# Power and weight tables of a state-space block: computed by GpSimd instead of VectorE

## The chip, the cores and the metric

The kernel runs on all 8 cores of one Trainium2 chip. The cores don't exchange data: each computes 128 of the 1024 output tokens and, for the recurrence, everything that its tokens depend on. The time is that of the slowest core, in microseconds. Most executions of one kernel agree within 0.3%.

## The reference

One layer of a diffusion backbone, d_model 2048, with 1024 latent tokens on a 16 by 64 grid behind 256 context tokens:

```
shift, scale, gate = silu(c) @ ada_w + ada_b      # the same with c_ctx for the context
h    = rmsnorm(x) * (1 + scale) + shift           # hc: the context, likewise
proj = h @ in_w                                   # u_pool (1024), u_ssm (1024), z (2048)
pool = box means of u_pool over windows 2, 4, 8, 16, minus the token, times pool_w, times pool_scale
hs   = forward and backward scan of  s <- a_bar * s + b_bar * u_ssm     (64 groups x 64 complex states)
y    = gelu(Re(C hs) + D u_ssm);  ssm = (y @ glu_w)[first] * sigmoid((y @ glu_w)[second])
out  = final_rmsnorm(x + gate * (concat(pool, ssm) * silu(z)) @ out_w)
```

a_bar = exp(lambda * dt) is complex and constant over tokens. The kernel uses that: it takes tokens in sub-chunks of L = 8 and chunks of 128 tokens (OC = 16 sub-chunks), and needs powers of a_bar: those of a sub-chunk, `AS` (a_bar to the powers 0, 8, 16, ... 120 and 128), and those of a chunk, `AP` (powers 0, 128, ... 1024), masked and picked for each core into the slot weights `W9`. These two tables are what the change is about. They depend on lambda and dt alone.

## The kernel before

The work is written out by hand for each engine's queue, with semaphores between them. Five stages follow one another: sums of squares of x and the raw parameters (0 to about 48 us); the modulation together with the first part of the projection (48 to 234 us); the rest of the state-space projection beside the pooling sums (to about 430 us); the recurrence with the weights of z, gate and pool in between; the last two products and the final norm.

The change lies in the second stage. It has four blocks, b = 0 to 3. In each block:

- SyncE keeps a ring of four `ada_buf` tiles of 512 KB filled (L305). TensorE multiplies 16 of them (L491), in four bursts of four tiles. From block 1 on it does behind each burst the projection steps of one row group k of the previous block (`u_steps1(k)`, lines L458 to L460, one k of 16: 8 x 3 matmuls), which wait for `h_ready` of that k. Then it turns the block's modulation (L506), for which `ada_row` is copied (L738, L1064).
- VectorE adds the bias (`mod`, L1074), which releases `mod_evicted` and with it TensorE's next block. For each of the four k of the block it does `y_scale` (L1081, L1082: x_in times gmul times the inverse norm) and, after ScalarE has written the high part of h (L743, L744), `h_low` (L1087, L1088), which gives `h_ready`. For every second k it also makes the low part of a weight tile, `w_lo` (L1057). All of these but `mod` read two tensors in SBUF.
- GpSimd only issues DMAs here: the weight tiles `w_raw` 0 to 7 (`w1_load`, L1380), two buffers, tile j behind `w_lo` j - 2.

VectorE makes the tables at the end of two blocks. Behind block 0 stands `sub_chunk_powers()` (L1027 to L1036), behind block 1 `slot_weights()` (L1040 to L1051). It then raises `tables_ready`. GpSimd waits for that behind w_raw 3, and stores AS (two DMAs, L1397) and W9_first (one, L1398) to DRAM scratch; only then does it issue w_raw 4 and 5. The stored tables are read back at about 430 us.

The tables lie in SBUF where h will be written: ptmp, pk and W9_first in the rows of k = 8 to 11, AS and AP in those of k = 12 to 14. So VectorE waits at the head of block 2, before `mod`, until all three stores have landed:

```
                if b == 2:
                    dve.wait_ge(sm("tables_stored"), 16 * 3)
                dve.wait_ge(sm("mod_done"), b + 1)
```

Of the kernel before, what the change touches and what calls it, by code (L numbers as in the profile page):

```python
# [22 lines left out]
SG, SH, SN = 64, 16, 64  # L23
KT = D // 128
L = 8
NC = TOK // L
OC = OWN // L
NSLOT = TOK // OWN
NPAST = NSLOT - 1
NCTX = TC // OWN  # L30
NOTH = NCORES - 1
# [19 lines left out]
def hybrid_block(nc, a, out):  # L51
# [4 lines left out]
    ALU, ACT, AX = mybir.AluOpType, mybir.ActivationFunctionType, mybir.AxisListType  # L56
    es = ExitStack()
    with es:
# [7 lines left out]
        as_scr, w9_scr = scratch("as_scr", [128, OC, 2, SG]), scratch("w9_scr", [128, NPAST, 2, SG])  # L66
# [22 lines left out]
        pw = con("pw", [128, L + 1, 2, SG])  # L89
# [9 lines left out]
        omask = con("omask", [128, NOTH])  # L99
        csel = con("csel", [128, NCTX, NPAST])  # L100
# [22 lines left out]
        def in_row(k):  # L123
            return region(hi_row(k), hi_row(k) + TOK * 4)
# [12 lines left out]
        ptmp = [in_row(8 + i)(f"ptmp{i}", [128, L, 2, SG]) for i in range(2)]  # L137
        pk = in_row(10)("pk", [128, L, 2, SG])

        AS = [in_row(12 + i)(f"AS{i}", [128, OC // 2 + 1, 2, SG]) for i in range(2)]  # L140
        AP = in_row(14)("AP", [128, NPAST, 2, SG])
        W9_first = in_row(11)("W9_first", [128, NPAST, 2, SG])


# [85 lines left out]
        def sm(name):  # L230
            if name not in S:
                S[name] = es.enter_context(nc.semaphore(name))
            return S[name]
# [661 lines left out]
        def _(dve):  # L895
# [3 lines left out]
            def link(ins):  # L899

                count[0] += 1
                ins.then_inc(sm("dve_chain"), 1)
                dve.wait_ge(sm("dve_chain"), count[0])
# [87 lines left out]
            def powers(table, count_, tmp):  # L991

                m = 1
                while m < count_:
                    n = min(m, count_ - m)
                    src = table[:, 1:n + 1, :, :]
                    link(TT(tmp[0][:, 0:n, :, :], src, table[:, m:m + 1, 0:1, :].broadcast_to([128, n, 2, SG]), ALU.mult))
                    link(TT(tmp[1][:, 0:n, :, :], src, table[:, m:m + 1, 1:2, :].broadcast_to([128, n, 2, SG]), ALU.mult))
                    link(TT(table[:, m + 1:m + n + 1, 0, :], tmp[0][:, 0:n, 0, :], tmp[1][:, 0:n, 1, :], ALU.subtract))
                    link(TT(table[:, m + 1:m + n + 1, 1, :], tmp[0][:, 0:n, 1, :], tmp[1][:, 0:n, 0, :], ALU.add))  # L1000
                    m += n
# [4 lines left out]
            for rows, way in ((slice(0, 64), slice(L - 1, None, -1)), (slice(64, 128), slice(0, L))):  # L1006
                src = pw[rows, way, :, :]
                TT(ptmp[0][rows, :, :, :], src, kr[rows], ALU.mult)
                link(TT(ptmp[1][rows, :, :, :], src, ki[rows], ALU.mult))
            link(TT(pk[:, :, 0, :], ptmp[0][:, :, 0, :], ptmp[1][:, :, 1, :], ALU.subtract))  # L1010
            TT(pk[:, :, 1, :], ptmp[0][:, :, 1, :], ptmp[1][:, :, 0, :], ALU.add).then_inc(sm("pk_ready"), 1)
            for r in range(4):
                dve.wait_ge(sm("pT_done"), r + 1)
                dve.tensor_copy(pT[r // 2][:, 2 * (r % 2):2 * (r % 2) + 2, :, :].rearrange("p t ri n -> p (t ri n)"), ps[0:SG, 5 + r % 2, :]) \
# [5 lines left out]
            link(TS(v, ps[:, 0, 0:TOK // 4], 1.0 / D, EPS, ALU.mult, ALU.add))  # L1020
            rsqrt(r, v, t)
            dve.sem_inc(sm("rstd_ready"), 1)

            def sub_chunk_powers():

                half = OC // 2
                dve.tensor_copy(AS[0][:, 0, :, :], pw[:, 0, :, :])  # L1027
                link(dve.tensor_copy(AS[0][:, 1, :, :], pw[:, L, :, :]))
                powers(AS[0], half, ptmp)
                link(dve.tensor_copy(AS[1][:, 0, :, :], AS[0][:, half, :, :]))  # L1030
                t, n = [x[:, 0:half, :, :] for x in ptmp], half
                for ri in range(2):
                    e = TT(t[ri], AS[0][:, 1:, :, :], AS[1][:, 0:1, ri:ri + 1, :].broadcast_to([128, n, 2, SG]), ALU.mult)
                link(e)
                TT(AS[1][:, 1:, 0, :], t[0][:, :, 0, :], t[1][:, :, 1, :], ALU.subtract)
                link(TT(AS[1][:, 1:, 1, :], t[0][:, :, 1, :], t[1][:, :, 0, :], ALU.add))  # L1036

            def slot_weights():

                dve.tensor_copy(AP[:, 0, :, :], pw[:, 0, :, :])  # L1040
                link(dve.tensor_copy(AP[:, 1, :, :], AS[1][:, OC // 2, :, :]))
                powers(AP, NPAST - 1, ptmp)

                for k in range(NOTH):
                    for rows, p in ((slice(0, 64), NOTH - 1 - k), (slice(64, 128), k)):
                        e = TS(W9_first[rows, NCTX + k, :, :], AP[rows, p, :, :], omask[rows, k:k + 1], None, ALU.mult)
                link(e)
                for s in range(NCTX):
                    link(TS(W9_first[:, s, :, :], AP[:, 0, :, :], csel[:, s, 0:1], None, ALU.mult))
                    for p in range(1, NPAST):  # L1050
                        link(STT(W9_first[:, s, :, :], AP[:, p, :, :], csel[:, s, p:p + 1], W9_first[:, s, :, :], ALU.mult, ALU.add))  # L1051
                dve.sem_inc(sm("tables_ready"), 1)


            def w_lo(t, raw, hi, lo):
                dve.wait_ge(sm("w_hi_ready"), t + 1)
# [4 lines left out]
            for b in range(4):  # L1061
                dve.wait_ge(sm("ada_used"), KT * (b + 1))
                for q in range(2, 4):
                    dve.tensor_copy(ada_row[32 * q:32 * q + 2, :], ps[32 * q:32 * q + 2, 7, ADA]).then_inc(sm("ada_row_ready"), 1)  # L1064
                if b == 1:
                    dve.wait_ge(sm("p_stored"), 16 * 2 * GQ)
# [3 lines that stand above are left out]
                cols = ps[:, 7, 0:16].rearrange("p (r s q v) -> p s q r v", r=2, s=2, q=2)  # L1070
                for s in range(2):
                    for q in range(2):
                        ks = slice(4 * b + 2 * q, 4 * b + 2 * q + 2)
                        e = TT(mod[:, s, ks, :], cols[:, s, q, :, :], adab[:, s, ks].unsqueeze(2).broadcast_to([128, 2, 2]), ALU.add)  # L1074
                link(e)
                ks = slice(4 * b, 4 * b + 4)
                dve.sem_inc(sm("mod_evicted"), 1)
                link(STT(gmul[:, ks, :], mod[:, 0, ks, :], 1.0, ng[:, ks].unsqueeze(2).broadcast_to([128, 4, 2]), ALU.add, ALU.mult))

                def y_scale(k):  # L1080
                    STT(x_in[:, 2 * k + 1, 0:TC], x_in[:, 2 * k + 1, 0:TC], gmul[:, k, 1:2], rstd_bc[:, 0:TC], ALU.mult, ALU.mult)  # L1081
                    STT(x_in[:, 2 * k + 1, TC:], x_in[:, 2 * k + 1, TC:], gmul[:, k, 0:1], rstd_bc[:, TC:], ALU.mult, ALU.mult).then_inc(sm("y_scaled"), 1)  # L1082

                def h_low(k):
                    dve.wait_ge(sm("h_hi_ready"), k + 1)
                    hi = h2[:, 2 * k, :].bitcast(f32)
                    STT(h2[:, 2 * k + 1, 0:TC], x_in[:, 2 * k + 1, 0:TC], mod[:, 1, k, 1:2], hi[:, 0:TC], ALU.add, ALU.subtract)  # L1087
                    STT(h2[:, 2 * k + 1, TC:], x_in[:, 2 * k + 1, TC:], mod[:, 1, k, 0:1], hi[:, TC:], ALU.add, ALU.subtract) \  # L1088
                        .then_inc(sm("h_ready"), 1)

                y_scale(4 * b)
                for k in range(4 * b, 4 * b + 4):
                    if k % 2 == 0:
                        w_lo(k // 2, w_raw1, w_hi1, w_lo1)
                    if k < 4 * b + 3:
                        y_scale(k + 1)
                    h_low(k)

                if b == 0:
                    sub_chunk_powers()  # L1100
                if b == 1:
                    slot_weights()


            def vertical(i, between):
# [256 lines left out]
        def _(gp):  # L1362
            TT = gp.tensor_tensor
            count = [0]

            def link(ins):

                count[0] += 1
                ins.then_inc(sm("gp_chain"), 1)
                gp.wait_ge(sm("gp_chain"), count[0])  # L1370
# [3 lines left out]
            gp.affine_select(out=ident[:, :], in_=ident[:, :], compare_op=ALU.not_equal, fill=1.0, base=0,  # L1374
                             pattern=[[-1, 128]], channel_multiplier=1).then_inc(sm("ident_ready"), 1)

            def w1_load(j):
                if j >= 2:
                    gp.wait_ge(sm("w_lo_ready"), j - 1)
                gp.dma_start(w_raw1[j % 2][:, :, :], a["w_ssm1"][j]).then_inc(sm(f"w1_loaded{j % 2}"), 16)  # L1380
# [7 lines left out]
                    gp.dma_start(p_scr[:, L // 2 * i:L // 2 * (i + 1), :, g, :].rearrange("q t ri n -> q (t ri) n"),  # L1388
                                 pT[i][g::GQ, :, :, :].rearrange("p t ri n -> p (t ri) n")).then_inc(sm("p_stored"), 16)

            for j in range(2, 8):
                w1_load(j)
                if j == 3:

                    gp.wait_ge(sm("tables_ready"), 1)
                    for i in range(2):
                        gp.dma_start(as_scr[:, OC // 2 * i:OC // 2 * (i + 1), :, :], AS[i][:, 0:OC // 2, :, :]).then_inc(sm("tables_stored"), 16)  # L1397
                    gp.dma_start(w9_scr, W9_first[:, :, :, :]).then_inc(sm("tables_stored"), 16)  # L1398


            gp.wait_ge(sm("w_used"), 8)
# [175 lines left out]
```

## Time and profile before

| | before |
|---|---|
| median of 3 runs | 928.91 us (925.49 to 930.24) |
| profiled execution, slowest core (core 6): span | 929.4 us |
| spans of the eight cores | 909.0 to 929.4 us |
| TensorE / VectorE / GpSimd busy | 72% / 61% / 33% |

The span runs from the first to the last instruction of a core. Times in a timeline are microseconds from the start of that core's span; PE is TensorE's matmuls, DVE VectorE, ACT ScalarE, POOL GpSimd, SPq the queue of SyncE. The number in square brackets at the end of a row is the idle time of the engine before it, and behind the arrow stands what ended that idle time. The program's buffer numbers are left out, so W9_first and w9_scr read W_first and w_scr.

### The profile page before, as it was taken

The numbers are of one execution on the slowest core, as the hardware profiler recorded it, in microseconds if no ns is written. First come the engines' busy times: TensorE is split into PE (matmuls) and PEld (weight loads), VectorE is DVE, ScalarE is ACT, GpSimd is POOL, SyncE is SP. The second block draws the span as 40 slices with busy tenths as digits, with TensorE's granted clock in tenths as the row PEclk, the third lists the DMA queues.
The fourth block names the chain that finished last, engine by engine and source line by source line (L and its number), as shares of the span: only waits on it lengthen the run. The fifth ranks groups of instructions, "written<-read, shape, count | busy, mean of one in ns | idle before, by whom it ended". The sixth has DMA issues, their size and how long they took to land.

```text
span 929.4 us, 10285 instructions; the slowest of 8 cores (909.0 to 929.4 us)
## 1 busy us (share of the span) xinstructions
PE 671.8 (72%) x3872; PEld 443.6 (48%) x3872; DVE 565.7 (61%) x923; ACT 127.9 (14%) x223; POOL 305.7 (33%) x438
## 2 busy tenths in 40 slices
PE   1566986678797879795145668965856596898995
PEld 0022554457676758684022326632545485483442
DVE  4636584615798998941654596479849886800014
ACT  2603120312211101100000000110001011101011
POOL 0010001000245544446554475463744594100000
PEclk9975998698898999897677777877868788878998
DMA  8979767650512123168789878978988954765991
GB/s 246 328 223 270 240 201 241 221 191 23 133 55 85 46 75 91 50 130 242 161 189 217 230 221 219 194 229 216 280 222 201 222 185 111 226 202 172 286 336 45
DMA packets 93707, 173.25 MB, mean 186 GB/s; under 512 B 26709, under 2 KB 54357, under 8 KB 93145
## 3 DMA queue, kind: packets, MB, share of 16 engines
q1 hardware_dynamic: 59178, 151.03, 57.3%
q10 hardware_dynamic: 32000, 12.07, 6.2%
q0 software_dynamic: 2480, 9.50, 2.8%
q8 instruction: 30, 0.49, 0.2%
q14 instruction: 19, 0.16, 0.1%
HBM read 155.20 MB, written 13.17 MB: 181 GB/s over the span
## 4 chain that ended last, share of the span: by engine, by line
PE 37%; DMA 31%; DVE 23%; SPq 4%; issue 3%; ACT 1%; POOL 1%; ACTq 1%; DVEq 0%; POOLq 0%
DMA w<-in_w_z 7%; DMA w<-in_ada_gate 6%; DMA ada_buf<-in_ada_mod 5%; PE ps L611 5%; PE ps L561 4%; DMA X<-u_scr 4%; PE ps L624 4%; DMA x_in<-in_xT 3%; PE ps L601 3%; PE ps L458 3%; DVE v_run L1116 3%; PE ps L459 3%; PE ps L460 3%; DVE pad L1126 2%; DVE v_run L1121 2%
## 5 line engine op out<-in xcount | busy, mean ns | idle before, releaser
L458 PE MATMUL ps<-h,w_hi 128*128 128x512 f32 (+1 forms) x384 | 147.8, 385 | 44.7 <-DVE w_lo L1057 30.2
L459 PE MATMUL ps<-h,w_hi 128*128 128x512 f32 (+1 forms) x384 | 144.6, 377 | 0.0
L460 PE MATMUL ps<-h,w_lo 128*128 128x512 f32 (+1 forms) x384 | 143.4, 374 | 0.0
L561 PE MATMUL ps<-w,h_own 128*128 128x512 f32 x128 | 75.2, 737 | 57.0 <-DMA w<-in_w_z 56.9
L458 PEld LDWEIGHTS ps<-h,w_hi 128*128 128x128 f32 x384 | 78.2, 204 | 65.5 <-issue 25.0
L459 PEld LDWEIGHTS ps<-h,w_hi 128*128 128x128 f32 x384 | 78.2, 204 | 11.6
L460 PEld LDWEIGHTS ps<-h,w_lo 128*128 128x128 f32 x384 | 77.4, 202 | 12.6
L1474 POOL TENSOR_TENSOR TG<-BT,PT 128x512 f32<-128x512 f32 x32 | 43.3, 1354 | 100.2 <-DMA BT<-in_b_rows 97.8
L561 PEld LDWEIGHTS ps<-w,h_own 128*128 128x128 f32 x128 | 29.0, 240 | 96.9 <-DMA w<-in_w_z 63.2
L624 PE MATMUL ps<-X,E 128*128 128x160 f32 x256 | 48.0, 352 | 37.1 <-DMA X<-u_scr 18.6
L624 PEld LDWEIGHTS ps<-X,E 128*128 128x128 f32 x256 | 45.5, 233 | 47.7 <-issue 27.7
L491 PE MATMUL ps<-ada_buf,cs 128*2 128x256 f32 x512 | 41.9, 451 | 27.3 <-DMA ada_buf<-in_ada_mod 14.7
L1249 DVE TENSOR_TENSOR TV<-ps,WT 128x1280 f32<-128x1280 f32 x16 | 23.8, 1490 | 56.5 <-PE ps L624 56.1
L813 ACT ACTIVATE strip<-ps 16x240 f32<-16x240 f32 x64 | 23.1, 362 | 226.1 <-PE ps L639 195.9
L611 PE MATMUL ps<-w,brT 128*128 128x512 f32 x96 | 47.7, 658 | 3.3 <-DMA w<-in_out_w 3.3
L549 PE MATMUL ps<-w,cs 128*1 128x512 f32 x128 | 27.4, 696 | 30.4 <-DMA w<-in_ada_gate 30.4
L1259 DVE TENSOR_REDUCE sred<-TV 128x80 f32<-128x1280 f32 x32 | 46.1, 1480 | 2.3
L1475 POOL TENSOR_TENSOR TG<-BT,PT 128x512 f32<-128x512 f32 x32 | 47.0, 1468 | 0.0
L731 ACT ACTIVATE w_hi<-w_raw 128x512 fp32r<-128x512 f32 (+1 forms) x32 | 21.7, 682 | 164.4 <-PE ps L460 144.4
L1057 DVE TENSOR_TENSOR w_lo<-w_raw,w_hi 128x512 fp32r<-128x512 f32 (+1 forms) x32 | 27.5, 861 | 23.5 <-ACT w_hi L731 22.1
L433 PE MATMUL ps<-sq,ones 128*32 128x320 f32 x128 | 19.5, 741 | 28.7 <-ACT sq L717 28.7
L573 PE MATMUL ps<-w,dif 128*128 128x256 f32 x128 | 33.7, 424 | 8.2 <-DMA w<-in_w_pool 8.2
(243 smaller groups left out, 1150.1 us busy)
## 6 DMA issues: line engine op xcount, KB each, us to landing
ada_buf<-in_ada_mod SPq DMA_DIRECT2D x64, 512.0 KB, 6.9
w<-in_w_z SPq DMA_DIRECT2D x32, 512.0 KB, 8.4
w<-in_ada_gate SPq DMA_DIRECT2D x32, 512.0 KB, 13.1
w<-in_out_w SPq DMA_DIRECT2D x32, 512.0 KB, 13.1
x_in<-in_xT SPq DMA_DIRECT2D x8, 1280.0 KB, 19.4
PT<-p_scr SPq DMA_DIRECT2D x16, 512.0 KB
BT<-in_b_rows SPq DMA_DIRECT2D x16, 512.0 KB
w<-in_w_pool SPq DMA_DIRECT2D x16, 512.0 KB, 11.6
```

The costliest lines, as they stand in the source:

```text
L458: pe.matmul(dst, wh, ah, start=start, stop=False, skip_group_check=True)
L459: pe.matmul(dst, wh, al, start=False, stop=False, skip_group_check=True)
L460: return pe.matmul(dst, wl, ah, start=False, stop=stop, skip_group_check=True)
L491: mm = pe.matmul(ps[32 * q:32 * q + 2, 7, ADA], cs[:, k, :], ada_buf[n % 4][:, q, :], start=k == 0, stop=k == KT - 1)
L561: mm = pe.matmul(ps[:, 7, :], h_own[k // 8][:, k % 8, :], w[:, NB * kk:NB * (kk + 1)], start=k == 0, stop=k == KT - 1)
L573: mm = pe.matmul(ps[:, 6 + pool_group(i) // 2, PGW * (i % 2):PGW * (i % 2 + 1)], dif[i % 2][:, k, :], w[:, PGW * kk:PGW * (kk + 1)], start ...
L601: mm = pe.matmul(ps[:, 4 + n, :], yT[:, i, :], w[:, NB * n:NB * (n + 1)], start=False, stop=i == 7)
L611: mm = pe.matmul(ps[:, n, :], brT[:, i, :], w[:, NB * n:NB * (n + 1)], start=i == 0, stop=False)
L624: mm = pe.matmul(ps[:, g, NC * ri:NC * (ri + 1)], E[:, q % 2, g, ri, :], X[:, s, g, :], start=True, stop=True)
L1259: e = dve.tensor_reduce(sred[:, i, :, :].rearrange("p g s -> p (g s)"), t.rearrange("p g s c -> p (g s) c"), AX.X, ALU.add)
L1474: TT(t0, bt, pt[:, 0:1, :].broadcast_to([128, 2, GQ * 64]), ALU.mult)
L1475: link(TT(t1, bt, pt[:, 1:2, :].broadcast_to([128, 2, GQ * 64]), ALU.mult))
```

## The change

Both tables are made by GpSimd. The functions keep their arithmetic except the selection at the end: a broadcast multiply for each half of the partitions in place of 14 scaled copies, and for each of the two context slots one multiply of all nine powers by their selectors and four adds, in place of one scaled copy and eight multiply-adds on VectorE. `chosen`, a new tile for that, lies in the row of pk. GpSimd starts behind its fourth weight load (w_raw 3), stores AS as soon as it is there, then computes and stores W9_first, and issues w_raw 4 to 7 after that. VectorE's wait for `tables_stored` at block 2 stays.

```diff
             link(TT(pk[:, :, 0, :], ptmp[0][:, :, 0, :], ptmp[1][:, :, 1, :], ALU.subtract))
-            TT(pk[:, :, 1, :], ptmp[0][:, :, 1, :], ptmp[1][:, :, 0, :], ALU.add).then_inc(sm("pk_ready"), 1)
+            link(TT(pk[:, :, 1, :], ptmp[0][:, :, 1, :], ptmp[1][:, :, 0, :], ALU.add))
+            dve.sem_inc(sm("pk_ready"), 1)
...
-                if b == 0:
-                    sub_chunk_powers()
-                if b == 1:
-                    slot_weights()
...
+            def powers(table, count_, tmp):
+
+                m = 1
+                while m < count_:
+                    n = min(m, count_ - m)
+                    src = table[:, 1:n + 1, :, :]
+                    TT(tmp[0][:, 0:n, :, :], src, table[:, m:m + 1, 0:1, :].broadcast_to([128, n, 2, SG]), ALU.mult)
+                    link(TT(tmp[1][:, 0:n, :, :], src, table[:, m:m + 1, 1:2, :].broadcast_to([128, n, 2, SG]), ALU.mult))
+                    TT(table[:, m + 1:m + n + 1, 0, :], tmp[0][:, 0:n, 0, :], tmp[1][:, 0:n, 1, :], ALU.subtract)
+                    link(TT(table[:, m + 1:m + n + 1, 1, :], tmp[0][:, 0:n, 1, :], tmp[1][:, 0:n, 0, :], ALU.add))
+                    m += n
+
+            def sub_chunk_powers():
+
+                half = OC // 2
+                gp.tensor_copy(AS[0][:, 0, :, :], pw[:, 0, :, :])
+                link(gp.tensor_copy(AS[0][:, 1, :, :], pw[:, L, :, :]))
+                powers(AS[0], half, ptmp)
+                link(gp.tensor_copy(AS[1][:, 0, :, :], AS[0][:, half, :, :]))
+                t, n = [x[:, 0:half, :, :] for x in ptmp], half
+                for ri in range(2):
+                    e = TT(t[ri], AS[0][:, 1:, :, :], AS[1][:, 0:1, ri:ri + 1, :].broadcast_to([128, n, 2, SG]), ALU.mult)
+                link(e)
+                TT(AS[1][:, 1:, 0, :], t[0][:, :, 0, :], t[1][:, :, 1, :], ALU.subtract)
+                link(TT(AS[1][:, 1:, 1, :], t[0][:, :, 1, :], t[1][:, :, 0, :], ALU.add))
+
+            def slot_weights():
+
+                gp.tensor_copy(AP[:, 0, :, :], pw[:, 0, :, :])
+                link(gp.tensor_copy(AP[:, 1, :, :], AS[1][:, OC // 2, :, :]))
+                powers(AP, NPAST - 1, ptmp)
+                gp.wait_ge(sm("small_loaded"), 16 * 6)
+                for rows, way in ((slice(0, 64), slice(NOTH - 1, None, -1)), (slice(64, 128), slice(0, NOTH))):
+                    e = TT(W9_first[rows, NCTX:, :, :], AP[rows, way, :, :],
+                           omask[rows, :].unsqueeze(2).unsqueeze(3).broadcast_to([64, NOTH, 2, SG]), ALU.mult)
+                link(e)
+                for s in range(NCTX):
+                    link(TT(chosen[:, :, :, :], AP[:, :, :, :], csel[:, s, :].unsqueeze(2).unsqueeze(3).broadcast_to([128, NPAST, 2, SG]), ALU.mult))
+                    link(TT(chosen[:, 0:4, :, :], chosen[:, 0:4, :, :], chosen[:, 4:8, :, :], ALU.add))
+                    link(TT(chosen[:, 0:2, :, :], chosen[:, 0:2, :, :], chosen[:, 2:4, :, :], ALU.add))
+                    link(TT(chosen[:, 0, :, :], chosen[:, 0, :, :], chosen[:, 1, :, :], ALU.add))
+                    link(TT(W9_first[:, s, :, :], chosen[:, 0, :, :], chosen[:, NPAST - 1, :, :], ALU.add))
...
-            for j in range(2, 8):
+            for j in range(2, 4):
                 w1_load(j)
-                if j == 3:
-
-                    gp.wait_ge(sm("tables_ready"), 1)
-                    for i in range(2):
-                        gp.dma_start(as_scr[:, OC // 2 * i:OC // 2 * (i + 1), :, :], AS[i][:, 0:OC // 2, :, :]).then_inc(sm("tables_stored"), 16)
-                    gp.dma_start(w9_scr, W9_first[:, :, :, :]).then_inc(sm("tables_stored"), 16)
+
+            gp.wait_ge(sm("pk_ready"), 1)
+            gp.wait_ge(sm("pT_evicted"), 4)
+            sub_chunk_powers()
+            for i in range(2):
+                gp.dma_start(as_scr[:, OC // 2 * i:OC // 2 * (i + 1), :, :], AS[i][:, 0:OC // 2, :, :]).then_inc(sm("tables_stored"), 16)
+            slot_weights()
+            gp.dma_start(w9_scr, W9_first[:, :, :, :]).then_inc(sm("tables_stored"), 16)
+
+            for j in range(4, 8):
+                w1_load(j)
```

## Rows read from the trace of the kernel before

**Rows 1.** Cores: span and mean granted clock of each core.

```profile
core 0: 923.2 us, clock 0.834
...
core 3: 922.4 us, clock 0.838
...
core 6: 929.4 us, clock 0.836
```

**Rows 2.** Chain that ended last, 119 to 206 us: start, length, what.

```profile
152.13 15.80 DMA w_scr<-W_first
```

**Rows 3.** Timeline of VectorE, core 6, blocks 0 to 2: start, length, instruction.

```profile
96.77 0.22 DVE L1027 COPY AS<-pw 128x128 f32<-128x128 f32 x1
...
118.90 0.37 DVE L1074 TENSOR_TENSOR mod<-ps,adab 128x4 f32<-128x4 f32 x4 [4.52 <-PE ps L506]
...
124.08 1.28 DVE L1088 SCALAR_TENSOR_TENSOR h<-x_in,mod,h 128x1024 fp32r<-128x1024 f32 x1
...
134.22 0.22 DVE L1040 COPY AP<-pw 128x128 f32<-128x128 f32 x1
...
151.90 0.88 DVE L1064 COPY ada_row<-ps 2x256 f32<-2x256 f32 x2 [1.19 <-PE ps L491]
167.96 0.37 DVE L1074 TENSOR_TENSOR mod<-ps,adab 128x4 f32<-128x4 f32 x4 [15.17 <-DMA w_scr<-W_first]
```

**Rows 4.** Timeline of TensorE, core 6, block 2 and head of block 3.

```profile
125.41 0.75 PE L458 MATMUL ps<-h,w_hi 128*128 128x512 f32 x1 [3.78 <-DVE h L1088]
...
132.04 1.91 PE L491 MATMUL ps<-ada_buf,cs 128*2 128x256 f32 x32
...
142.97 1.03 PE L491 MATMUL ps<-ada_buf,cs 128*2 128x256 f32 x8 [0.84 <-DMA ada_buf<-in_ada_mod]
...
156.74 0.51 PE L506 MATMUL ps<-ident,ada_row 128*128 128x8 f32 x4
168.53 3.60 PE L491 MATMUL ps<-ada_buf,cs 128*2 128x256 f32 x32 [11.27 <-DVEq L1077]
```

**Rows 5.** Timeline of VectorE, core 0, head of block 2.

```profile
161.46 0.37 DVE L1074 TENSOR_TENSOR mod<-ps,adab 128x4 f32<-128x4 f32 x4 [9.07 <-DMA w_scr<-W_first]
```

**Rows 6.** Timeline of VectorE, core 3, head of block 2.

```profile
165.08 0.37 DVE L1074 TENSOR_TENSOR mod<-ps,adab 128x4 f32<-128x4 f32 x4 [12.57 <-DMA w_scr<-W_first]
```

**Rows 7.** Timeline of GpSimd, core 6: its fourth weight load, and a lone multiply.

```profile
92.26 0.56 POOL L1380 DMA_DIRECT2D w_raw<-in_w_ssm  x1 [6.67 <-DVE w_lo L1057]
...
408.31 2.39 POOL L1436 TENSOR_TENSOR pdif<-pdif,inv_bc 128x1024 f32<-128x1024 f32 x1
```

**Rows 8.** Timeline, core 6, 430 to 475 us: GpSimd and VectorE.

```profile
436.86 1.26 POOL L1474 TENSOR_TENSOR TG<-BT,PT 128x512 f32<-128x512 f32 x1 [3.01 <-DMA BT<-in_b_rows]
...
446.76 1.49 DVE L1249 TENSOR_TENSOR TV<-ps,WT 128x1280 f32<-128x1280 f32 x1
447.16 0.72 POOL L1478 TENSOR_TENSOR E<-TG 128x256 f32<-128x256 f32 x1
448.06 0.40 POOL L1486 TENSOR_TENSOR tb<-bq,kap 128x128 f32<-128x128 f32 x1 [0.18 <-POOL E L1478]
```

**Rows 9.** Timeline, core 6, 268 to 284 us: VectorE alone, then beside GpSimd.

```profile
275.24 0.49 DVE L1116 SCALAR_TENSOR_TENSOR v_alt<-h,rmask,v_run 128x256 f32<-128x256 f32 x1
...
277.40 0.65 POOL L1427 TENSOR_TENSOR hz<-hz 128x276 f32<-128x276 f32 x1
277.51 0.82 DVE L1121 SCALAR_TENSOR_TENSOR v_run<-h,rmask,v_run 128x256 f32<-128x256 f32 x1
...
281.17 2.40 POOL L1436 TENSOR_TENSOR pdif<-pdif,inv_bc 128x1024 f32<-128x1024 f32 x1
281.29 2.82 DVE L1057 TENSOR_TENSOR w_lo<-w_raw,w_hi 128x512 fp32r<-128x512 f32 x1
```

**Rows 10.** Windows, core 6: the last columns are PE clock, DMA share, GB/s.

```profile
134.00:152.00 18.00, 15.67 (x113) 10.01 (x114) 15.54 (x48) 0.10 (x1) 0.93 (x2) 0.91 0.78 234
152.00:168.00 16.00, 5.25 (x28) 4.38 (x27) 0.80 (x3) 0.65 (x2) 1.73 (x4) 0.74 0.86 281
```

More of the change, by code:

```diff
@@ L141, in hybrid_block @@
         AP = in_row(14)("AP", [128, NPAST, 2, SG])
+        chosen = in_row(10)("chosen", [128, NPAST, 2, SG])
         W9_first = in_row(11)("W9_first", [128, NPAST, 2, SG])
@@ L1022, in _ @@
             dve.sem_inc(sm("rstd_ready"), 1)
[L1024 to L1052, printed above, removed]
             def w_lo(t, raw, hi, lo):
```

## The prediction

> **What bounds the kernel now.** I read the spans of the cores first. The slowest is core 6; cores 0 and 3 follow 6 to 7 us behind [rows 1], and the result is the largest of the eight, so a change has to be summed on more than one core. The profiled span of core 6 is 929.4 us, 0.5 above the median of the runs, 928.91; I add differences to the median.
>
> The chain of waits goes, near the change, through 15.8 us of the store of W9_first, to 167.9 us [rows 2]. The timeline of VectorE shows what that does: at the head of block 2 it sits idle for 15.17 us before `mod`, where the head of block 1 costs 4.52 [rows 3]. The stall is the difference, 10.65 us, and TensorE has it too: 11.27 us idle before the first burst of block 3 [rows 4]. On core 0 the same difference is 9.07 - 4.52 = 4.55 us [rows 5], on core 3 12.57 - 4.52 = 8.05 [rows 6]. That is all that the change can win there: VectorE's own table work is hidden. The second part starts at 134.22, behind the last h of the block, and ends in time for the next `ada_row`, which finds VectorE idle for 1.19 us, waiting for TensorE [rows 3]. The first part, from 96.77 [rows 3], lies behind the last h of block 0, before TensorE has got to it. So taking the instructions off VectorE saves nothing by itself; what counts is when the last store lands.
>
> TensorE is the clock of this stage: burst, wait for h, four k of projection. It already waits 3.78 us for the first h of block 1's rows [rows 4].
>
> **Removed.** The stall at block 2: up to 10.65, 4.55 and 8.05 us on cores 6, 0 and 3, if the stores land before TensorE has turned block 2's modulation, at 157.25 [rows 4].
>
> **Added on GpSimd.** Prices of lone instructions: 1024 elements a partition 2.39 us [rows 7], 512 1.26, 256 0.72, 128 and less 0.40 at most [rows 8]. From 512 to 1024 it is 1.13/512 = 2.2 ns an element; 1152 elements are then 2.67, 896 are 2.11.
> - Powers of one table: multiplies 2 x (0.40 + 0.72 + 1.26), adds 2 x (0.40 + 0.40 + 0.72) = 7.8 us.
> - `sub_chunk_powers`: 7.8 + three copies 1.2 + 2 x 2.39 + 2 x 1.26 = 16.3 us.
> - Stores of AS: two issues at 0.56, that of a load [rows 7], 1.1 us.
> - `slot_weights`: two copies 0.8 + 7.8 + masks 2 x 2.11 + two slots of 2.67 + 1.26 + 0.72 + 2 x 0.40 = 10.9; together 23.7 us.
>
> It starts at 92.8, behind the fourth load [rows 7]. VectorE is still at block 0's h until 96.77 [rows 3], which costs GpSimd some 2 us by the mechanism below; then VectorE is free. The first part ends near 111, its stores are issued by 112.3, the powers of AP end near 120.5. At that moment block 1 starts on VectorE (118.90 [rows 3]), and GpSimd has about 15 us left.
>
> **The collision.** VectorE beside GpSimd: an instruction on two SBUF tensors of 256 elements takes 0.49 alone, 0.82 while a GpSimd instruction of 0.65 runs; a `w_lo` that meets GpSimd's 2.40 us multiply takes 2.82 and ends only when that has ended [rows 9]. In that stretch they alternate, one for one. With one operand in PSUM (1.49 for 1280 elements, at VectorE's usual pace) there is no such delay while GpSimd's 0.72 and 0.40 run at their price [rows 8]. All of VectorE's instructions up to the first h of a block but `mod` and the `ada_row` copies read two SBUF tensors. There are seven: y_scale x2, w_lo, y_scale x2, h_low x2; they end at 125.36 [rows 3], and TensorE starts on them at 125.41 [rows 4].
>
> In seven turns GpSimd does about the last two adds of AP (0.72 each), the two masks (2.11 each), then 2.67, 1.26 and 0.72: 10.3 us. Each meeting overlaps a little: 0.49 + 0.65 against the 0.82 seen gives 0.3 us, smaller where neither has a gap before it. Bounds: 10.3 - 7 x 0.35 = 7.9 and 10.3. I take 0.17 a meeting: **9.1 us** later for the first h of block 2's matmuls. It matters little whether GpSimd is some microseconds earlier or later: the seven turns before and after have similar sums. The second h comes 7 us behind the first (two VectorE turns of 256 and two of 1024 elements, 3.2 us, and GpSimd's 0.40, 0.40, 2.67, 1.26, less overlap); TensorE needs 132.04 - 125.41 = 6.6 and 1.9 for one k and one burst [rows 4], so only the first is on the path.
>
> The Trainium skill says of this (SBUF — State Buffer, section Who interferes with whom) that a VectorE instruction with two SBUF inputs contends with a GpSimd instruction that reads SBUF, and that the pair is an exclusive lock for the whole instruction. The rows above agree in kind. By its letter nothing overlaps, and the sum would be 10.3 instead of 9.1, 1.2 us more.
>
> **Moved DMAs.** The AS stores (two of 512 KB) go out at 112, behind TensorE's last burst of block 1, and fight with tiles of a burst behind which TensorE waits for h anyway: nothing, at worst 1 us. GpSimd finishes: 15 us left at 120.5, and in front of its twelve instructions as many of VectorE's, at some 0.8 us (seven take 5.7) less the overlaps, so 8 more, about **144**. Then W9_first's store (576 KB), w_raw 4 and 5 (384 KB each). With the landing time of before, 15.8, the store is there at 160, and TensorE will turn block 2 at 157.25 + 9.1 = 166.3: the wait is gone. w_raw 4 stands behind the stores as before, and they go out earlier than 152.13. w_raw 6 and 7 have their own waits and stay.
>
> But these 1.38 MB now meet the refill of `ada_buf`. Before, four tiles (2.1 MB) took from the burst at 132.04 to the last at 142.97, with TensorE already waiting for them [rows 4]; the window of that stretch moved 234 GB/s at a DMA share of 0.78, the next, full of stores, 281 [rows 10]. Shifted by 9.1, the refill has some 1.5 MB left when the stores start; 2.9 MB at 281 are 10.3 us, ending near 154.3 instead of 152.1. Cost: 2.2, say **2.5 us**, between 0 (they fit in the free share) and 5 (1.38 MB at 281, all in front).
>
> The clock: TensorE now idles longer before block 2's first k, and shorter before block 3. The granted clock was 0.91 and 0.74 in the two windows [rows 10]; the cold start moves, it doesn't vanish. Nothing, +-1.
>
> The linked `pk_ready` adds one wait of a tenth on VectorE in the first stage, where TensorE's transposes of pk stand behind half of block 0's products: nothing.
>
> **The sum.** Core 6: -10.65 + 9.1 + 2.5 = +1.0, span 930.4. Core 0: -4.55 + 11.6 = +7.0, 930.2. Core 3: -8.05 + 11.6 = +3.5, 925.9. Slowest 930.4; on the median of the runs 929.9. The kernel becomes more even and no faster. Later stages start from this one's end, so I pass the shift on whole.
>
> **Rivals.**
> 1. *The stall goes and nothing pays for it.* VectorE slips in between GpSimd's instructions, or h has slack. For it: where both instructions are short, VectorE's 0.49 grows only to 0.82, by half of GpSimd's 0.65. Against: GpSimd's instructions here are longer, the 2.40 one of rows 9 held `w_lo` to its end, and TensorE waits for exactly this h. Core 6 to 918.8, core 0 to 918.7: **918.5**. Halfway, with half of the collision on the path, core 0 sets 923.2 - 4.55 + 4.6 + 1 = 924.3: 924.
> 2. *Slower: the collision at its full price and the stores on top.* One mechanism: GpSimd's tables under VectorE's block 1. Meetings without overlap (10.3), the 1.38 MB in front of the refill (5), a colder clock behind the long idle (1): 16.3, less 10.65: +5.7, **934.6**; core 0 +11.8, 935.0. It decides from 15.3 us on (+4.65 on core 6). It is also where it ends if GpSimd's strided and broadcast shapes cost a third more than the rows: tables done near 157, the store landed at 173 instead of 166.
> 3. *The tables still gate block 2.* As the last: with everything else at my values and landing at 168 or later, the stall only moves. Same time, 929 to 932; part of my own case.
>
> **How the numbers follow.** A measurement of this kernel tells 0.5%, 4.6 us, from no change. My case (926 to 933.5) has 0.53, nearly all of it same; rival 1 in full 0.11, halfway 0.14, half of that faster by the bound; rival 2 0.22. Faster 0.18, same 0.58, slower 0.24. The range for 8 in 10: the halfway case below, rival 2 in above: 922 to 935.5.
>
> **What would show it.** In VectorE's timeline of the changed kernel, the instructions from y_scale of block 1 on should grow (the 1024-element ones from 1.28 to 2 to 4 us), the first h should come 8 to 10 us later against `mod`, and TensorE's idle time before its first L458 of block 2 grow from 3.8 to about 13 us. `mod` of block 2 should then wait for TensorE, not for a store. GpSimd's last table instruction should end near 144; if at 135, it met nobody. The last tile of the second burst should land 2 us later against the burst. Wrong if h_low of block 1 ends near 125 as before (rival 1), or if `mod` of block 2 names the store again (rival 2 or 3).

## The result and the profile after

The changed kernel takes 942.83 us, median of 4 runs (940.25 to 948.86), against 929.58 (925.49 to 931.36) for the kernel before in the same comparison: ratio 1.016, 95% interval 1.0118 to 1.0203. The prediction was 929.9 with a range up to 935.5, "same" at 0.58. The kernel is slower, and the time lies outside the range. Measured again later with more runs, the ratio is 1.0127 (1.0083 to 1.0172). In some executions the cores of a die show a lower granted clock, or the time lies over 1.5% above the fastest of the same kernel; the medians of times count all executions, the ratios and the means over cores leave these out, so a ratio and the quotient of two medians can differ.

The profiled execution after has a time of 940.25 us; its slowest core is core 2. The view of the cores, to be read beside [rows 1]:

```profile
core 2: 938.4 us, clock 0.832
...
core 6: 916.2 us, clock 0.845
```

It is another core than before. On all eight the first h of block 1 comes late. In the kernel before (core 6) the two instructions behind block 1's `mod` were these:

```profile
119.42 0.17 DVE L1078 SCALAR_TENSOR_TENSOR gmul<-mod,ng 128x8 f32<-128x8 f32 x1 [0.15 <-DVE mod L1074]
119.62 0.48 DVE L1081 SCALAR_TENSOR_TENSOR x_in<-x_in,gmul,rstd_bc 128x256 f32<-128x256 f32 x1
```

VectorE's timeline of core 2 in the changed kernel, start, length and instruction, from block 1's `mod` (L1045, before L1074) to the first complete h (L1059, before L1088):

```profile
120.07 0.37 DVE L1045 TENSOR_TENSOR mod<-ps,adab 128x4 f32<-128x4 f32 x4 [4.58 <-PE ps L507]
120.59 1.29 DVE L1049 SCALAR_TENSOR_TENSOR gmul<-mod,ng 128x8 f32<-128x8 f32 x1 [0.15 <-DVE mod L1045]
121.92 2.41 DVE L1052 SCALAR_TENSOR_TENSOR x_in<-x_in,gmul,rstd_bc 128x256 f32<-128x256 f32 x1
124.25 2.28 DVE L1053 SCALAR_TENSOR_TENSOR x_in<-x_in,gmul,rstd_bc 128x1024 f32<-128x1024 f32 x1
126.46 1.48 DVE L1028 TENSOR_TENSOR w_lo<-w_raw,w_hi 128x768 fp32r<-128x768 f32 x1
127.86 0.67 DVE L1052 SCALAR_TENSOR_TENSOR x_in<-x_in,gmul,rstd_bc 128x256 f32<-128x256 f32 x1
128.45 1.47 DVE L1053 SCALAR_TENSOR_TENSOR x_in<-x_in,gmul,rstd_bc 128x1024 f32<-128x1024 f32 x1
129.84 2.33 DVE L1058 SCALAR_TENSOR_TENSOR h<-x_in,mod,h 128x256 fp32r<-128x256 f32 x1
132.09 2.28 DVE L1059 SCALAR_TENSOR_TENSOR h<-x_in,mod,h 128x1024 fp32r<-128x1024 f32 x1
```

GpSimd at the same time:

```profile
118.44 3.41 POOL L1377 TENSOR_TENSOR W_first<-AP,omask 64x896 f32<-64x896 f32 x2
121.93 2.11 POOL L1381 TENSOR_TENSOR chosen<-AP,csel 128x1152 f32<-128x1152 f32 x1
124.12 1.33 POOL L1382 TENSOR_TENSOR chosen<-chosen 128x512 f32<-128x512 f32 x1
125.53 1.59 POOL L1383 TENSOR_TENSOR chosen<-chosen 128x256 f32<-128x256 f32 x1
127.19 1.05 POOL L1384 TENSOR_TENSOR chosen<-chosen 128x128 f32<-128x128 f32 x1
...
128.92 2.97 POOL L1381 TENSOR_TENSOR chosen<-AP,csel 128x1152 f32<-128x1152 f32 x1
```

The lines show the two engines taking turns. The y_scale of 256 elements, 0.48 us before, begins at 121.92 and lasts 2.41, as long as GpSimd's 2.11 from 121.93 and a little more; GpSimd's add of 256 elements, 0.72 before [rows 8], lasts 1.59 while the y_scale of 1024 elements finishes. Even gmul, 8 elements in a partition, takes 1.29 where it took 0.17, and ends with GpSimd's masks. Each engine waits out the other's instruction.

TensorE sees it as a late h, and then as a slow refill (bursts of L492, before L491):

```profile
134.43 0.80 PE L459 MATMUL ps<-h,w_hi 128*128 128x512 f32 x1 [7.58 <-DVE h L1059]
140.98 1.91 PE L492 MATMUL ps<-ada_buf,cs 128*2 128x256 f32 x32
149.05 0.61 PE L492 MATMUL ps<-ada_buf,cs 128*2 128x256 f32 x8 [1.08 <-DMA ada_buf<-in_ada_mod]
150.59 0.61 PE L492 MATMUL ps<-ada_buf,cs 128*2 128x256 f32 x8 [0.93 <-DMA ada_buf<-in_ada_mod]
151.83 1.03 PE L492 MATMUL ps<-ada_buf,cs 128*2 128x256 f32 x8 [0.62 <-DMA ada_buf<-in_ada_mod]
153.18 1.03 PE L492 MATMUL ps<-ada_buf,cs 128*2 128x256 f32 x8 [0.32 <-DMA ada_buf<-in_ada_mod]
...
167.85 0.51 PE L507 MATMUL ps<-ident,ada_row 128*128 128x8 f32 x4
```

The last four tiles are waited for, one by one, where before two were (the last of them in [rows 4]). The last comes 12.2 us behind the start of the burst, against 10.9 before. The stall on the stores is gone. Block 2's `mod` waits for TensorE and comes 0.1 us behind the turn:

```profile
168.47 0.37 DVE L1045 TENSOR_TENSOR mod<-ps,adab 128x4 f32<-128x4 f32 x4 [4.58 <-PE ps L507]
```

One core proves little here, so I read the same four marks on all eight cores of each profile. Means over the eight cores, in us, from block 1's `mod` to the first matmul on its h, from there to the end of block 2's turn (the matmuls of L506, now L507, that turn its modulation), from there to block 2's `mod`, and then to block 3's:

| kernel | mod to h | h to turn | turn to mod 2 | mod 2 to mod 3 |
|---|---|---|---|---|
| before | 6.5 | 32.0 | 6.5 | 37.2 |
| before, second profile (e10) | 6.5 | 32.1 | 6.1 | 37.8 |
| after | 14.4 | 36.3 | 0.1 | 38.1 |
| after, second profile (e6) | 14.3 | 35.6 | 0.1 | 38.0 |
| e1 masks after h | 8.7 | 30.6 | 1.6 | 39.3 |
| e2 memsets | 7.7 | 35.7 | 0.1 | 37.1 |
| e7 stores out | 14.2 | 34.7 | 0.1 | 37.5 |
| e4 AS stored early | 6.5 | 30.8 | 3.3 | 38.0 |
| e5 VectorE, split | 6.5 | 32.9 | 0.1 | 37.5 |
| e8 the same, loads first | 6.6 | 31.0 | 0.1 | 37.2 |
| e11 = e8 again | 6.5 | 32.9 | 0.1 | 37.7 |
| e9 = e5 + reads | 15.1 | 35.6 | 0.1 | 37.1 |

One profile's mean of "h to turn" moves by up to 2 us between two profiles of one kernel (e8 and e11), the first and third columns by less than 0.5. In the block the change costs +7.9, +4.3 and -6.4: +5.8; by the second profiles +7.8, +3.5 and -6.0: +5.3.

The table is counted from block 1's `mod`, and so it hides what comes before. On the mean core that mark stands at 115.6 to 117.9 us of the span in the first seven rows and at 119.4 to 122.2 in the last five. In those five VectorE makes the tables and AS goes out at 100 to 107 us; the kernel before stores it at 145 to 151, the kernels with GpSimd's tables at 105 to 113. e4 differs from the kernel before in this alone and has the latest mark, 122.2, in an execution that its ratio leaves out (935.1 us); the four others are 2.4 to 4.2 us behind the two profiles before. That the early store is what delays block 1 is the likely reading; one pair of profiles per kernel doesn't show more.

### The profile page after: what moved, and what is told of

Read it like the earlier page. It is cut to its first block, busy times and chain, and to the rows that moved or that the text cites. A ratio compares the mean times of both kernels' runs of the same rounds, so it can differ in the third digit from the quotient of the medians.

```text
span 938.4 us, 10266 instructions; the slowest of 8 cores (915.2 to 938.4 us)
## 1 busy us (share of the span) xinstructions
PE 677.2 (72%) x3872; PEld 446.3 (48%) x3872; DVE 546.0 (58%) x858; ACT 127.9 (14%) x223; POOL 347.0 (37%) x483
## 4 chain that ended last, share of the span: by engine, by line
PE 35%; DMA 28%; DVE 23%; SPq 6%; ACTq 3%; issue 3%; ACT 1%; POOL 1%; DVEq 0%; POOLq 0%
DMA ada_buf<-in_ada_mod 7%; DMA w<-in_w_z 6%; DMA w<-in_ada_gate 5%; PE ps L562 4%; PE ps L459 4%; PE ps L612 4%; PE ps L460 3%; PE ps L602 3%; PE ps L461 3%; DVE v_run L1083 3%; DVE v_run L1088 3%; DMA X<-u_scr 3%; DVE pad L1093 2%; PE ps L625 2%; DVE w_lo L1028 2%
## 5 line engine op out<-in xcount | busy, mean ns | idle before, releaser
L459 PE MATMUL ps<-h,w_hi 128*128 128x512 f32 (+1 forms) x384 | 149.7, 390 | 45.8 <-DVE w_lo L1028 29.6
L460 PE MATMUL ps<-h,w_hi 128*128 128x512 f32 (+1 forms) x384 | 146.1, 380 | 0.0
L459 PEld LDWEIGHTS ps<-h,w_hi 128*128 128x128 f32 x384 | 79.0, 206 | 68.0 <-issue 23.2
L460 PEld LDWEIGHTS ps<-h,w_hi 128*128 128x128 f32 x384 | 79.3, 206 | 11.4
L492 PE MATMUL ps<-ada_buf,cs 128*2 128x256 f32 x512 | 42.7, 449 | 25.8 <-DMA ada_buf<-in_ada_mod 24.3
L1028 DVE TENSOR_TENSOR w_lo<-w_raw,w_hi 128x512 fp32r<-128x512 f32 (+1 forms) x32 | 30.2, 947 | 19.7 <-ACT w_hi L732 18.2
L1035 DVE COPY ada_row<-ps 2x256 f32<-2x256 f32 x8 | 3.4, 426 | 65.0 <-PE ps L492 64.9
```

The lines of the kernel that those rows point to most:

```text
L459: pe.matmul(dst, wh, ah, start=start, stop=False, skip_group_check=True)
L460: pe.matmul(dst, wh, al, start=False, stop=False, skip_group_check=True)
L492: mm = pe.matmul(ps[32 * q:32 * q + 2, 7, ADA], cs[:, k, :], ada_buf[n % 4][:, q, :], start=k == 0, stop=k == KT - 1)
L1028: TT(lo[t % 2][:, :, :], raw[t % 2][:, :, :], hi[t % 2][:, :, :].bitcast(f32), ALU.subtract).then_inc(sm("w_lo_ready"), 1)
```

## The experiments

Each was run on one chip with its group and with the kernel before beside it. The groups are e1, e2 and e4; e5 to e8; e9 to e11.

**e1: GpSimd's masks and selections wait for block 1's h.**

```diff
                 gp.wait_ge(sm("small_loaded"), 16 * 6)
+                gp.wait_ge(sm("h_ready"), 8)
```

> The changed kernel, but GpSimd waits for all h of block 1 before the masks and selections (the 15 us of its work that lay under VectorE's block 1). Port theory: the first h of block 2's matmuls comes 6.5 us behind mod again instead of 14.3; GpSimd then ends near 150, W9_first's store lands at 158 to 166, so a stall of 0 to 8 us may come back at block 2; 930 to 937 us. Rival, the loss sits in the DMAs that were moved and not in VectorE: they are only later here, 942 or more.

931.82 us, the kernel before 936.26, ratio 0.9974 (0.9941 to 1.0007): equal to before, and the loss of the change is gone by one wait. The wait moves two things, though: GpSimd's reads, and with them the store and the loads behind them, so "h to turn" is short again too (30.6 us), and a stall of 1.6 us is back. e2 tells the two apart. GpSimd's last adds for AP still met VectorE, hence 8.7 us and not 6.5. Its work by itself, on core 4:

```profile
133.60 3.42 POOL L1378 TENSOR_TENSOR W_first<-AP,omask 64x896 f32<-64x896 f32 x2 [13.12 <-DVE h L1059]
...
140.65 0.73 POOL L1384 TENSOR_TENSOR chosen<-chosen 128x256 f32<-128x256 f32 x1
```

The 256-element add is 0.73 here and 1.59 under VectorE's block.

**e2: memsets in the place of the masks and selections.**

```diff
-                for rows, way in (...): e = TT(W9_first[...], AP[...], omask[...], ALU.mult)
...
+                for _ in range(13):
+                    link(gp.memset(chosen[:, :, :, :], 0.0))
+                link(gp.memset(W9_first[:, :, :, :], 0.0))
```

> The changed kernel with the masks and selections left out (W9_first is filled with zeros) and memsets of about the same total time, 15 us, in their place: GpSimd stays as busy at the same time, its DMAs stay where they are, but it reads nothing from SBUF. Theory of the shared read port: VectorE's first h comes 6.5 to 7 us behind mod, 8 us off the changed kernel's 943: 933 to 937 us. Rival, any GpSimd activity slows VectorE: h stays at 14 us, 943 us.

931.86 us, before 936.26, ratio 0.9966 (0.9932 to 1.0001). GpSimd is as busy, its store and loads go out at the same time, and only the reads are gone. Core 3, GpSimd's row and three of VectorE's:

```profile
122.30 14.45 POOL L1377 MEMSET chosen<- 128x1152 f32 x13
```

```profile
124.51 1.27 DVE L1053 SCALAR_TENSOR_TENSOR x_in<-x_in,gmul,rstd_bc 128x1024 f32<-128x1024 f32 x1
125.71 0.47 DVE L1058 SCALAR_TENSOR_TENSOR h<-x_in,mod,h 128x256 fp32r<-128x256 f32 x1
126.10 1.27 DVE L1059 SCALAR_TENSOR_TENSOR h<-x_in,mod,h 128x1024 fp32r<-128x1024 f32 x1
```

VectorE runs at its own pace, 1.27 and 0.47, through 14 us of GpSimd's writes. It takes GpSimd's reads to hold it up. The Trainium skill (SBUF — State Buffer, section Who interferes with whom) says that a VectorE instruction with two SBUF inputs contends with a GpSimd instruction that reads SBUF and not with one that only writes it; both halves agree with this kernel's rows, 2.28 against 1.27 us.

"h to turn" stays long, 35.7 us: that part of the loss is not GpSimd's reads. In the kernel before the stall stood in its place: "h to turn" and stall together are 38.5 us there and 35.9 here.

**e6: the changed kernel again**, without an edit, for the size of the loss.

> The changed kernel, unchanged, on the chip of this group. So far it was 943 against 930 in four runs each, but the mean over its cores moved by 7 us, not 13, and on the chip of the first experiments the kernel before has a slowest core at 933.4 us. If the loss of the stages seen in the traces (+7.9 on the first h, +4.3 to the turn, -6.4 of stall) is all, it is 6 to 8 us above the kernel before, ratio 1.007. If there is more, as the first measurement says, 1.012 to 1.016.

948.2 us, before 933.94, ratio 1.0127 (1.0083 to 1.0172): there is more than the block. The mean over the eight cores is 927.9 us against 919.8, +8.1. The time, which is that of the slowest core, is 944.4 against 932.8 in the mean of the same executions, +11.6 (their medians: 945.7 and 932.3, +13.4).

**e7: the table stores cut to 1/8 and 1/9** of their size; the scratch is filled from a weight tensor behind the pads' memsets.

```diff
-    gp.dma_start(as_scr[:, OC // 2 * i:OC // 2 * (i + 1), :, :], AS[i][:, 0:OC // 2, :, :])...
+    gp.dma_start(as_scr[:, OC // 2 * i:OC // 2 * i + 1, :, :], AS[i][:, 0:1, :, :])...
...
-            gp.dma_start(w9_scr, W9_first[:, :, :, :]).then_inc(sm("tables_stored"), 16)
+            gp.dma_start(w9_scr[:, 0:1, :, :], W9_first[:, 0:1, :, :]).then_inc(sm("tables_stored"), 16)
```

> The changed kernel with the table stores cut to 1/8 and 1/9 of their size, and the scratch filled instead from a weight tensor after the pads are cleared (the stored tables are left out; the same bytes are written, 100 us later). Stores theory: the refill of ada_buf in block 2 loses 0.6 of its 1.4 MB of company, so the interval from the first matmul on h to the turn goes from 36.3 us to 33 to 34, and the time falls 2 to 4 us against the changed kernel. Rival, the whole collision is with the two weight loads, or the refill is slow by itself: 36 us and no change.

937.15 us, before 933.94, ratio 1.0042 (1.0004 to 1.0081). The interval "h to turn" is 34.7 us, 0.9 to 1.7 less than with the stores, in the direction expected (33 to 34) and below what a single profile can tell. The mean over cores is 924.6, 3.3 less than e6: 4.8 of its 8.1 us remain, with the late h, 14.2 us here as well. The time falls further, by 8 us where 2 to 4 were expected; two thirds of the loss (1.0127 to 1.0042) go with the stores. So on the slowest core the stores weigh more than on the mean one, and why is open. A first form of this run (e3) has no time: it left 87.5% of the scratch for AS unwritten and so not finite.

**e4: the kernel before, AS stored early.** VectorE raises a semaphore behind block 0's part, and GpSimd waits for that before the AS stores.

```diff
                 if b == 0:
                     sub_chunk_powers()
+                    dve.sem_inc(sm("powers_ready"), 1)
...
-                    gp.wait_ge(sm("tables_ready"), 1)
+                    gp.wait_ge(sm("powers_ready"), 1)
                     for i in range(2): ...
+                    gp.wait_ge(sm("tables_ready"), 1)
```

> The kernel before, VectorE making the tables, but AS is stored as soon as it is there (behind block 0) instead of together with W9_first. If the stall at block 2 is made of bytes, three stores and two loads landing together, it shrinks from 2.5 to 10.7 us to about 0 to 4: 924 to 926 us. If it is the latency of one store behind the end of the table work, nothing changes: 929.5 us.

933.53 us, before 936.26, ratio 0.9961 (0.9912 to 1.001). The stall goes from 6.5 to 3.3 us on the mean core: the two AS stores made about half of it. Block 1's `mod` is later by 5 to 6 us in this profile, as said below the table, so part of this may only have moved. The mean over cores is 915.6, 3.9 below before; on the time the interval holds no change, and the 924 to 926 us expected were missed.

**e5: the tables on VectorE, split.** As e4; the powers of AP are made behind block 0 as well (`chunk_powers()`), and the masks and selections take the change's compact form, on VectorE behind block 1.

```diff
                 if b == 0:
                     sub_chunk_powers()
                     dve.sem_inc(sm("powers_ready"), 1)
+                    chunk_powers()
                 if b == 1:
                     slot_weights()          # masks and selections alone
```

> The kernel before, VectorE making the tables, in three edits: AS stored early, the powers of AP made behind block 0 as well (14.5 us of work in a gap of 16.7), and the masks and selections in the compact form of the change, some 7 us, behind block 1. No read port is shared, no first h is late (6.5 us), W9_first's store goes out 9 us earlier than before: the stall (6.5 us on the mean core) should be gone, the refill costs some 2 to 4 us more. 925 to 929 us, ratio 0.994 to 0.998. If the bytes of the store have to be paid in the stream of ada_buf wherever they go: 1.000.

936.97 us, before 933.94, ratio 1.0004 (0.9959 to 1.0049). The stall is gone in the profile (0.1) and h is on time (6.5), yet neither the time, from 6 of 13 executions, nor the mean over cores (919.0 against 919.8) shows it. The marks say where it went: block 1's `mod` is 3 to 4 us later, and block 3's `mod` comes at 197.0 us, only 1.3 to 2.5 earlier than in the two profiles before (198.3 and 199.5). The expected 0.994 to 0.998 missed; the other figure written down for it, 1.000 if the bytes have to be paid wherever they go, held.

**e8 and e11: e5, and w_raw 4 and 5 are issued ahead of the wait for the tables.** In e8's profile these loads go out at 126.83 and 134.07 on core 2, W9_first's store at 147.58.

```diff
             for j in range(2, 8):
                 w1_load(j)
                 if j == 3: ...                       # AS stores
+                if j == 5:
                     gp.wait_ge(sm("tables_ready"), 1)
                     gp.dma_start(w9_scr, W9_first[:, :, :, :])...
```

> As e5_dve_split, and GpSimd issues w_raw 4 and 5 before it waits for the tables, at about 122 and 129 us, where the ring of ada_buf is full and the DMA engines idle: 0.8 MB less meet the refill of block 2. If those bytes are what delays it, the interval from the first matmul on h to the turn goes back to 31 to 32 us and the time is 2 to 3 us below e5_dve_split. Rival, the loads never mattered: equal to it.

> e8_dve_split_loads again, to narrow its interval: 0.9967 with 0.9928 to 1.0006 so far, and 3.3 us less on the mean over cores. If the gain is real: 0.995 to 0.998 again. Rival, no gain: 1.000.

931.29 us (before 933.94), ratio 0.9967 (0.9928 to 1.0006), and 929.25 us (before 934.82), ratio 0.996 (0.9922 to 0.9998). The mean over cores falls by 3.3 and 3.5 us against the kernel before. It is the best of the kernels run, by 0.4%, just outside of noise once of twice. The term in the profile that should carry it, "h to turn", reads 31.0 and 32.9, so that it carries the gain is not shown. Block 3's `mod` stands at 195.2 and 196.6 us, 2.3 to 3.7 ahead of the mean of the two profiles before, so most or all of the gain lies ahead of that mark.

**e9: e5 with GpSimd's reads added.** The order of its queue stays.

```diff
+                    gp.wait_ge(sm("mod_evicted"), 2)
+                    for _ in range(4):
+                        link(TT(ptmp[0][:, :, :, :], ptmp[0][:, :, :, :], ptmp[1][:, :, :, :], ALU.mult))
                     gp.wait_ge(sm("tables_ready"), 1)
```

> e5_dve_split with the suspected cost alone: GpSimd, which only waits there, does four multiplies of 1024 elements on two SBUF tensors (2.4 us each) from the moment block 1's mod is there; the results are used by nobody, and no transfer is issued at another time in its order. Port theory: VectorE's first h comes 6.5 + 9.6 less some 1.5 of overlap, 14 to 15 us behind mod, as in the changed kernel, and the time rises by 7 to 8 us against e5_dve_split: 940 to 942 us, ratio 1.007 to 1.009 to the kernel before. Rival, a late first h is taken up by slack of TensorE or of the refill: h late, and less than 3 us on the time.

946.28 us, before 934.82, ratio 1.0176 (1.0109 to 1.0244), from five executions; 1.007 to 1.009 was expected. Four multiplies whose result nobody uses cost as much as the whole change. VectorE, core 7:

```profile
119.20 2.36 DVE L1083 SCALAR_TENSOR_TENSOR gmul<-mod,ng 128x8 f32<-128x8 f32 x1 [0.15 <-DVE mod L1079]
121.60 2.65 DVE L1086 SCALAR_TENSOR_TENSOR x_in<-x_in,gmul,rstd_bc 128x256 f32<-128x256 f32 x1
124.18 3.35 DVE L1087 SCALAR_TENSOR_TENSOR x_in<-x_in,gmul,rstd_bc 128x1024 f32<-128x1024 f32 x1
127.45 3.10 DVE L1062 TENSOR_TENSOR w_lo<-w_raw,w_hi 128x768 fp32r<-128x768 f32 x1
130.48 0.47 DVE L1086 SCALAR_TENSOR_TENSOR x_in<-x_in,gmul,rstd_bc 128x256 f32<-128x256 f32 x1
```

```profile
119.19 10.54 POOL L1407 TENSOR_TENSOR ptmp<-ptmp,ptmp 128x1024 f32<-128x1024 f32 x4 [11.78 <-DVEq L1082]
```

One GpSimd multiply for one VectorE instruction, four times, and the fifth is at its price. h comes 8.6 us later, where 7.5 to 8.5 were expected. The mean over cores is 11.3 us above e5 and 12.1 above its own kernel before, more than the delay itself. "h to turn" is 35.6 instead of 32.9, although the store goes out 18.1 us behind the first h, much as in e5 (17.8). A late h seems to lengthen what follows it too; 2.7 us is little more than two profiles of one kernel differ by, so that is indicated and not shown, and how it would come about is open.

**e10: the kernel before, profiled again.**

> The kernel before, once more, for a second profile of all eight cores. The prediction took the stall of the slowest core, 10.65 us, as what that core gets back. If stall and span go together, the slowest core has the largest stall here too (8 us or more). If they are unrelated, the mean over the cores (6.4 us) is what counts, and the slowest core shows any of 2 to 10.

933.47 us. Its slowest core is core 3, and core 6, the slowest of the first profile, is an ordinary one:

```profile
core 3: 931.7 us, clock 0.841
...
core 6: 919.4 us, clock 0.838
```

VectorE at the head of block 2 on core 3, answering to [rows 3, 5, 6]:

```profile
163.09 0.37 DVE L1074 TENSOR_TENSOR mod<-ps,adab 128x4 f32<-128x4 f32 x4 [10.36 <-DMA w_scr<-W_first]
```

10.36 - 4.52 is a stall of 5.8 us on the slowest core. Core 6 has 3.6 here, where it had 10.65; core 0 has 8.6 against 4.55. The stall changes from execution to execution, 2.5 to 10.7 us over both profiles. Over the eight cores of the first profile it goes with the span in part (correlation 0.68, where 1 is in step and 0 unrelated), in the second hardly (0.23). It goes more closely with the interval ahead of it: where "h to turn" is long the stall is short (correlation -0.74 over the sixteen cores). So the two are best read together. Their sum is 38.5 and 38.2 us in the two profiles before and 36.5 and 35.7 in the two after: what the change wins there is 2.0 to 2.5 us, against 7.8 to 7.9 for the late h.

## Why the prediction was wrong

**What bounds the stage, and that the stall goes: right.** The stall at block 2 is gone, and `mod` waits for TensorE, as said. Nothing speaks against the table work on VectorE being hidden, but no run tests it by itself.

**The collision: right in kind, near the low end in size.** 9.1 us were taken between bounds of 7.9 and 10.3; 7.9 and 7.8 were measured. GpSimd's wide operations with a broadcast factor came out cheaper than priced: 2.11 instead of 2.67 us for 1152 elements, 3.42 for both masks instead of 4.22. Its last table instruction ended at 137 on core 2, 48 us after it began, where 51 were predicted. And I counted seven turns; gmul is an eighth, which waits until GpSimd's instruction ends, however small it is itself. e2 and e9 show the mechanism from both sides.

**The moved DMAs: a term of 2.5 us that measured 4.3 and 3.5.** Its landing time was wrong as well: I took 15.8 us for the store of W9_first, and on the eight cores of the changed kernel it took 3.3 to 9.0. The bounds were 0 and 5, so the size is within them. What makes the rest is not shown. Where the store went out ahead of the burst, on 5 of the 16 cores of the two profiles, "h to turn" is 35.0 us, on the 11 others 36.4; e7 takes 0.9 to 1.7 off with most of the stores; and e9 has 2.7 us more with the store in its old place behind the h. Each of these differences is within the scatter of single profiles. The clock term, nothing, was right as far as these marks tell: from the first matmul on h to the next burst TensorE takes 7.1 and 6.9 us, against 6.8 and 7.1 before.

**The step that failed: "Core 6: -10.65".** I subtracted the stall that the slowest core showed in one execution, and took the largest of three such sums as the new time. In that execution the slowest core also had the largest stall; in the next another core is slowest, with an ordinary stall (e10: 5.8). On the mean core the stall is 6.1 to 6.5 us, and the costs stand on every core. With my own two costs, 9.1 + 2.5 - 6.45 = +5.2, and with the measured ones +5.3 to +5.8. The same sum on the slowest core of the second profile, core 3, gives 931.7 - 5.8 + 11.6, or +5.8. The +1.0 of the prediction rested on a coincidence of core and stall that one profile can't tell from a rule. Corrected, the sum reaches most of the +8.1 us measured on the mean over cores (e6) and about half of the +11.6 in time.

**Passing the shift on whole: right on the mean core as far as the profiles tell, not on the slowest.** Up to block 3's `mod` the change costs 6.1 and 6.2 us on the mean core. Behind that mark it costs 2.0 and 1.4 more, and the mean length of that part is anything from 717.2 to 721.1 us in the other kernels of the table but e9 (724.4). The time moved by 11.6 us where the mean over cores moved by 8.1. Over 12 executions of the changed kernel the time lies 17.1 us above the mean over cores, with a standard error (the uncertainty of that mean) of 1.1; over 57 of the kernel before it lies 13.2 above. In e2 and e7 it lies 12.3 and 11.9 above, in e9 15.3, with standard errors of 0.7 to 1.6. So the change also seems to spread the cores by some 4 us, and why is open. It is a term that the prediction doesn't have at all.

**The profiled execution.** In every run the time is the longest span plus 1.8 us, so the first profile's execution was one of 931.2, 2.3 above the median and not 0.5. It was a long one, as fits its large stall on its slowest core.

Rival 2, slower, at 0.22, had the direction, but not by its condition. It needed 15.3 us of cost against the one stall of core 6, and the two terms measured 11.3 to 12.2; with the mean stall these come out as slower too, and the rest is the open part above. Rival 1 is refuted by the late first matmuls of the changed kernel and by e9: a late first h is not absorbed.

## What to carry to other kernels

Before an engine that seems idle is given work, look at what runs beside it: GpSimd instructions that read SBUF took turns here, one for one, with VectorE instructions on two SBUF tensors, and the cost is nearly the sum of GpSimd's instructions in the few turns before whatever TensorE waits for. A wait that holds such work, and the transfers behind it, back until the urgent instructions are through (e1) took the whole loss away. Where a time is the slowest of several cores, sum a change with the mean of a wait over cores and over two profiles, not with the value of the core that happened to be last. And count from a mark ahead of everything that the change moves: e5 won 6 us of stall, and 3 to 4 of them were gone ahead of the mark from which the table counts.

## What the runs showed of the hardware

- A VectorE instruction of 8 elements a partition waited 1.29 and 2.36 us for a GpSimd read; the wait ended with GpSimd's instruction, whatever its own length.
- 14 us of GpSimd memsets beside the same VectorE instructions cost them nothing (1.27 and 0.47 us each); the first two of that block, beside GpSimd's last reading adds, did stretch.
- The store of W9_first, 576 KB, landed in 9.2 to 15.8 us on the eight cores of the kernel before, behind the two AS stores [rows 2], and in 3.3 to 9.0 us in the changed kernel. The shortest times, 3.3 and 3.6, are those of the cores 5 and 2, where it goes out 3 to 4 us ahead of the burst that starts the refill; on core 2 the DMA share was 0.00 just before, from 136 to 138 us:

```profile
w_scr<-W_first POOLq DMA_DIRECT2D x1, 576.0 KB, 3.6
```
